# Bringing each expert's token rows in through a DRAM buffer and transposes instead of selection matmuls

## The edit

The rows of all tokens are written once, right after routing, to a new DRAM buffer `slot_in`, each to the places of its two experts, with four indirect DMAs issued by GpSimd. Before each later expert, GpSimd loads that expert's 96 or 64 rows of 4 KB to SBUF (`e_rows`, in `o_scratch`), and TensorE turns them with eight transposes (`gather_turn`) at the point where it gathered before. The first expert is gathered as before. `slot_in` is filled once in layer 0, with eight DMAs of 0.39 MB. VectorE no longer makes a selection for the seven later experts and no longer works out `r_where`; it works out the write places `slot_w` and, for the last expert alone, `last_place`.

```diff
...
+        slot_w = sb("slot_w", [P, 4], I32)
...
+        last_place, last_w = stat[:, 56:58], stat[:, 58:60]
...
+        e_rows = o_scratch[0:CAP].rearrange("p a n -> p (a n)")
+        slot_in, slot_out = (io[name].rearrange("(r d) -> r d", d=D) for name in ("slot_in", "slot_out"))
         NO_SLOT = E * CAP
-        sel = take(768, NS, CAP)
-        r_prod, r_where = take(560, NS, E, E), take(688, NS, E)
+        sel = mixed[:, 0:NS * P].rearrange("p (s n) -> p s n", s=NS)[:, :, 0:CAP]
...
                 if layer == 0:
+                    for j in range(E):
+                        pool.dma_start(io["slot_in"][j * CAP * D:(j + 1) * CAP * D].rearrange("(p n) -> p n", p=P), mixed[:])\
+                            .then_inc(slots_zeroed, 16)
                     pool.dma_start(io["slot_out"][(E - 1) * CAP * D:E * CAP * D].rearrange("(p n) -> p n", p=P), mixed[:])\
                         .then_inc(slots_zeroed, 16)
...
-            pool.wait_ge(slots_zeroed, 16 * (3 + N_SHORT))
+            pool.wait_ge(slots_zeroed, 16 * (E + 3 + N_SHORT))
+            pool.wait_ge(slots_ready, 1)
+            pool.wait_ge(h_rows, NS)
+            for s in range(NS):
+                for k in range(2):
+                    g.indirect_dma_start(slot_in, bass.IndirectOffsetOnAxis(ap=slot_w[:, 2 * s + k:2 * s + k + 1].bitcast(U32), axis=0),
+                                         row[:, s, :], None).then_inc(slots_in, 16)
+            pool.wait_ge(slots_in, 64)
+            def load_rows(at):
+
+                lo, n = RANK_AT[at] * CAP, 32 * TILES_AT[at]
+                pool.dma_start(e_rows[0:n], slot_in[lo:lo + n, :]).then_inc(rows_in, 16)
+
+            load_rows(1)
             for at in range(1, E):
+                if at + 1 < E:
+                    pool.wait_ge(gather_done, at + 1)
+                    load_rows(at + 1)
                 pool.wait_ge(y_copied_act, at + 1)
                 pool.wait_ge(y_copied_dve, at + 1)
                 lo, tiles = RANK_AT[at - 1] * CAP, TILES_AT[at - 1]
@@ -768,9 +788,6 @@
                     rows = slot_out[lo:lo + 32 * tiles, QUARTER * q:QUARTER * q + QUARTER].rearrange("(t n) c -> n t c", n=32)
                     pool.dma_start(rows, e_y[32 * q:32 * q + 32, 0:tiles]).then_inc(y_stored, 16)
             pool.wait_ge(y_stored, 64 * (E - 1))
-            pool.wait_ge(slots_ready, 1)
-            pool.wait_ge(gather_done, E)
-            pool.wait_ge(sel_w_ready, 1)
...
-            def gather(at):
-
-                rows, bank = 32 * TILES_AT[at], 0 if at else 2
-                pe.wait_ge(sel_ready, at + 1)
-                if at:
-                    pe.wait_ge(hid_ready, DENSE_BLOCKS + TILE_AT[2 * at - 1] + 1)
+            def gather():
+
+                pe.wait_ge(sel_ready, 1)
                 for s in range(NS):
                     pe.wait_ge(h_rows, s + 1)
                     for kt in range(KT):
-                        ins = mm(ps[:, bank + kt // 4, P * (kt % 4):P * (kt % 4) + rows], row[:, s, P * kt:P * kt + P],
-                                 sel[:, s, 0:rows], start=(s == 0 and kt % 4 == 0), stop=(s == NS - 1), skip_group_check=True)
+                        ins = mm(ps[:, 2 + kt // 4, P * (kt % 4):P * (kt % 4) + CAP], row[:, s, P * kt:P * kt + P],
+                                 sel[:, s, :], start=(s == 0 and kt % 4 == 0), stop=(s == NS - 1), skip_group_check=True)
+                ins.then_inc(gather_done, 1)
+
+            def gather_turn(at):
+
+                rows = 32 * TILES_AT[at]
+                pe.wait_ge(rows_in, 16 * at)
+                pe.wait_ge(hid_ready, DENSE_BLOCKS + TILE_AT[2 * at - 1] + 1)
+                for kt in range(KT):
+                    ins = turn(ps[:, kt // 4, P * (kt % 4):P * (kt % 4) + rows], e_rows[0:rows, P * kt:P * kt + P],
+                               ident[0:rows, 0:rows])
                 ins.then_inc(gather_done, 1)
...
                             if e + 1 < E:
-                                gather(e + 1)
+                                gather_turn(e + 1)
...
-                        for s in range(NS):
-                            link(v.tensor_tensor(r_prod[:, s], r_at, mid(moe_pos[:, s, 0:E], E), ALU.mult))
-                            link(v.tensor_reduce(r_where[:, s, :], r_prod[:, s], AX, ALU.add))
...
-                    def select(at):
-
-                        rank = RANK_AT[at]
-                        where = r_where[:, :, rank:rank + 1] if at else moe_pos[:, :, 0:1]
-                        if at:
-                            dve.wait_ge(gather_done, at)
-                        v.tensor_tensor(sel, mid(iota[:, 0:CAP], NS), where.to_broadcast([P, NS, CAP]), ALU.is_equal)\
+                    def select():
+
+                        v.tensor_tensor(sel, mid(iota[:, 0:CAP], NS), moe_pos[:, :, 0:1].to_broadcast([P, NS, CAP]), ALU.is_equal)\
                             .then_inc(sel_ready, 1)
...
                                 ins = v.tensor_scalar(sel_w[:, s, t, :].rearrange("p (q n) -> p q n", q=4), mid(places[:, t, :], 4),
-                                                      r_where[:, s, E - 1:E], last_w[:, s:s + 1], ALU.is_equal, ALU.mult)
+                                                      last_place[:, s:s + 1], last_w[:, s:s + 1], ALU.is_equal, ALU.mult)
...
                         link(v.tensor_scalar(flag, flag, float(CAP), None, ALU.is_ge))
+                        link(v.tensor_scalar(other, iota[:, 0:4], float(P), c("pos")[:, 1:2], ALU.mult, ALU.add))
+                        link(v.scalar_tensor_tensor(other, other, float(NO_SLOT), raw, ALU.add, ALU.subtract))
+                        link(v.tensor_tensor(other, other, flag, ALU.mult))
+                        v.tensor_tensor(slot_w[:], raw, other, ALU.add).then_inc(slots_ready, 1)
                         of_token(mask, mid(r_at[:, E - 1, :], NS))
                         link(v.tensor_tensor(mask, mask, flag, ALU.max))
                         link(v.tensor_scalar(other, raw, -1.0, float(NO_SLOT), ALU.mult, ALU.add))
                         link(v.tensor_tensor(other, other, mask, ALU.mult))
-                        v.tensor_tensor(slot_r[:], raw, other, ALU.add).then_inc(slots_ready, 1)
+                        link(v.tensor_tensor(slot_r[:], raw, other, ALU.add))
+                        of_last(last_place, moe_pos[:, :, 0:E])
                         of_last(last_w, moe_w[:, :, 0:E])
...
-                    dve.wait_ge(slots_zeroed, 16 * (3 + N_SHORT))
-                    select(0)
+                    dve.wait_ge(slots_zeroed, 16 * (E + 3 + N_SHORT))
+                    select()
...
-                        if n % 2 == 0 and n + 2 < N_HALVES:
-                            select(n // 2 + 1)
...
+    io["slot_in"] = nc.dram_tensor("slot_in", ((slots + 4 * P) * d,), F32, kind="Internal").ap()
...
```

More of the change, by code:

```diff
@@ L304, in hybrid_step @@
         r_last = take(536, NS, E)
-        last_w = stat[:, 58:60]
+        last_place, last_w = stat[:, 56:58], stat[:, 58:60]
         f_y = take(0, NS, D)
@@ L312, in hybrid_step @@
         e_y = mixed[:].rearrange("p (t n) -> p t n", t=TILES)
-        slot_out = io["slot_out"].rearrange("(r d) -> r d", d=D)
+        e_rows = o_scratch[0:CAP].rearrange("p a n -> p (a n)")
+        slot_in, slot_out = (io[name].rearrange("(r d) -> r d", d=D) for name in ("slot_in", "slot_out"))
         NO_SLOT = E * CAP
-        sel = take(768, NS, CAP)
-        r_prod, r_where = take(560, NS, E, E), take(688, NS, E)
+        sel = mixed[:, 0:NS * P].rearrange("p (s n) -> p s n", s=NS)[:, :, 0:CAP]
         sel_w = o_scratch[:].rearrange("p a n -> p (a n)")[:, 0:NS * TILES * P].rearrange("p (s t n) -> p s t n", s=NS, t=TILES)
@@ L399, in hybrid_step @@
         y_half, xs_added = sem("y_half"), [sem("xs_added_0"), sem("xs_added_1")]
-        slots_zeroed, slots_ready, y_stored, y_back, y_joined = (
-            sem("slots_zeroed"), sem("slots_ready"), sem("y_stored"), sem("y_back"),
+        slots_zeroed, slots_ready, slots_in, rows_in, y_stored, y_back, y_joined = (
+            sem("slots_zeroed"), sem("slots_ready"), sem("slots_in"), sem("rows_in"), sem("y_stored"), sem("y_back"),
             sem("y_joined"))
@@ L1253, in route @@
                 keep_busy(6, 2)
-                gather(0)
+                gather()
             def logit_parts(s):
```

## The computation

```python
def moe_swiglu(h, router, wg, wu, wd):
    logits = (h @ router).astype(jnp.float32)
    top_v, top_i = lax.top_k(logits, TOP_K)
    w = jax.nn.softmax(top_v, axis=-1)
    gate = jnp.sum(jax.nn.one_hot(top_i, N_EXPERTS, dtype=jnp.float32) * w[..., None], axis=-2).astype(h.dtype)
    y = jnp.zeros_like(h)
    for e in range(N_EXPERTS):
        y = y + gate[..., e:e + 1] * swiglu(h, wg[e], wu[e], wd[e])
    return y
```

## Where the time went without the edit

| | us |
|---|---|
| median of 3 runs | 1561.75 |
| lowest and highest | 1559.35, 1564.46 |
| the profiled execution's own time | 1561.75 |
| span of the profile | 1559.8 |
| TensorE busy (matmuls) | 1475.7 (95%) |
| VectorE, ScalarE, GpSimd busy | 301.1, 160.7, 111.9 |
| DMA traffic | 482.47 MB, mean 309 GB/s |

### Profiler output for the unedited kernel

The page is one execution under the profiler, slowest core; times in us unless marked ns, Lnnn a source line. Parts: engine busy times, 40 slices in busy tenths (PEclk is TensorE's granted clock), DMA queues, the critical chain, the costliest instruction groups (busy, mean ns, idle before and its releaser), DMA issues.

```text
span 1559.8 us, 31178 instructions
## 1 busy us (share of the span) xinstructions
PE 1475.7 (95%) x14236; PEld 825.6 (53%) x14237; DVE 301.1 (19%) x657; ACT 160.7 (10%) x374; POOL 111.9 (7%) x187
## 2 busy tenths in 40 slices
PE   3999899999999998999999999999999979999995
PEld 0877447777777774454534544334445423343443
DVE  0246421000013475131110100101101000110132
ACT  1212231000002123210000000000000000000000
POOL 6032103000000230000000000000000000000100
PEclk7999899999999999999999999999999999999998
DMA  9647746544435376579999999999999999999991
GB/s 335 209 150 280 296 160 192 162 162 147 140 118 166 130 281 234 216 301 392 403 372 417 399 415 417 416 416 416 416 416 416 415 417 417 416 416 416 416 399 70
DMA packets 118995, 482.47 MB, mean 309 GB/s; under 512 B 10118, under 2 KB 55846, under 8 KB 112710
## 3 DMA queue, kind: packets, MB, share of 16 engines
q1 hardware_dynamic: 113436, 469.32, 77.2%
q0 software_dynamic: 5424, 11.12, 2.1%
HBM read 475.38 MB, written 5.02 MB: 308 GB/s over the span
## 4 chain that ended last, share of the span: by engine, by line
PE 75%; DMA 13%; DVE 5%; SPq 4%; ACT 2%; issue 1%; POOL 0%; DVEq 0%; POOLq 0%
PE ps L1331 24%; PE ps L1369 14%; DMA arena<-in_moe_w_up 11%; PE ps L1191 9%; PE ps L853 7%; PE ps L1199 4%; SPq L551 4%; PE ps L1157 4%; PE ps L801 3%; PE ps L1301 2%; DMA arena<-in_w_mod 1%; PE ps L835 1%; PE ps L1171 1%; PE ps L1179 1%; DVE o_scratch L1785 1%
## 5 line engine op out<-in xcount | busy, mean ns | idle before, releaser
L1331 PE MATMUL ps<-arena,scratch 128*32 128x448 f32 x5632 | 540.2, 542 | 21.0 <-DMA arena<-in_moe_w_up 15.4
L1331 PEld LDWEIGHTS ps<-arena,scratch 128*32 128x32 f32 x5632 | 185.9, 110 | 367.8 <-issue 318.0
L1369 PE MATMUL ps<-arena,scratch 128*32 128x256 f32 x4928 | 271.2, 379 | 0.7 <-DMA arena<-in_moe_w_down 0.7
L1369 PEld LDWEIGHTS ps<-arena,scratch 128*32 128x32 f32 x4928 | 159.7, 110 | 111.1 <-issue 3.8
L853 PE MATMUL ps<-arena,hT 128*128 128x256 f32 (+1 forms) x704 | 153.5, 376 | 0.0
L1191 PE MATMUL ps<-hT,arena 128*128 128x256 f32 x640 | 141.1, 379 | 0.0
L853 PEld LDWEIGHTS ps<-arena,hT 128*128 128x128 f32 x704 | 130.6, 190 | 17.8 <-issue 1.1
L2114 DVE TENSOR_TENSOR scratch<-scratch,ps 128x448 f32<-128x448 f32 x44 | 27.3, 621 | 573.1 <-ACT scratch L1660 573.1
L1191 PEld LDWEIGHTS ps<-hT,arena 128*128 128x128 f32 x640 | 121.6, 190 | 24.2 <-issue 8.6
L1660 ACT ACTIVATE scratch<-ps 128x448 f32<-128x448 f32 x44 | 24.0, 545 | 584.4 <-PE ps L1331 584.4
L769 POOL DMA_DIRECT2D slot_out<-mixed x28 | 15.1, 546 | 781.0 <-ACT mixed L1650 780.8
(11 more groups left out here) (378 smaller groups left out, 817.9 us busy)
## 6 DMA issues: line engine op xcount, KB each, us to landing
arena<-in_moe_w_gate SPq DMA_DIRECT2D x128, 896.0 KB, 24.1
arena<-in_moe_w_up SPq DMA_DIRECT2D x128, 896.0 KB, 24.1
arena<-in_moe_w_down SPq DMA_DIRECT2D x128, 896.0 KB, 23.8
arena<-in_w_mod SPq DMA_DIRECT2D x48, 1024.0 KB, 6.2
arena<-in_w_in SPq DMA_DIRECT2D x20, 1024.0 KB, 6.9
arena<-in_ffn_w_gate SPq DMA_DIRECT2D x11, 1024.0 KB, 5.3
arena<-in_ffn_w_up SPq DMA_DIRECT2D x11, 1024.0 KB, 8.0
arena<-in_ffn_w_down SPq DMA_DIRECT2D x11, 1024.0 KB
```

The source lines that it names most:

```text
L1331: ins = mm(ps[32 * g:32 * g + 32, 2 * t + w, 0:GW], e_h[:, kt, 32 * t:32 * t + 32], moe_slot((kind, n, kt))[:, GW * g:GW * g + GW], start= ...
L1369: ins = mm(y_part(q, t), e_hidT[n % 2][:, t, 32 * r:32 * r + 32], moe_slot(("down", n, j))[:, QUARTER * i:QUARTER * i + QUARTER], start=(n ...
```

## Expected

The prediction took the weight stream at 416 GB/s to set the end of the expert stage. It summed 1561.75 + 4.4 for five row loads - 1.5 for catching up to about 1564.7 us, and expected 1564.5 us, between 1556 and 1572.

## On the chip

The kernel now needs 0.73% more time.

The changed kernel takes 1574.01 us (median of 8 runs, 1569.57 to 1580.55) against 1562.03 us for the kernel before, measured beside it. The ratio, over all executions of both, is 1.0073 (95% interval 1.0055 to 1.0089): 0.7% or about 11.4 us slower (the two medians are 12.0 us apart). The profiled execution has a span of 1573.8 us.

What follows compares the result with a forecast made beforehand.

Steps and rivals of the forecast that it cites:

- the limit: Expert stage: the end is the landing of a late moe_w_up page from the 416 GB/s weight stream, plus fixed work.
- TensorE's saving: Expert stage: some 18.5 us less TensorE work, off the path after 900 us; about 1.5 us of catching up counted.
- the row loads are never waited for: Expert stage: no stall on row loads expected, as each has an expert's time, over 70 us.
- the fill costs nothing that shows: Layer 0: the initial fill of 3.1 MB meets DMA engines at 2% a little later; counted as nothing.
- the price of a row load: Expert stage: the five later reads, 1.8 MB at 416 GB/s, displace weights, +4.4 us.
- the writes and the first two reads vanish in unused room before 900 us: Expert stage, 700 to 900 us: 10 us of unused stream takes the writes and first two reads, at no cost.
- The forecast's other side: Expert stage: TensorE's order matters more, a third of 18.5 us comes through, traffic in gaps, 1555.5 us; faster had 0.17.

## Afterwards

### Why the prediction was right about the limit and wrong about the price

The prediction was 1564.5 us (1556 to 1572); the kernel took 1574.01 us, outside the range. **The main cause of the loss: the expert stage ends with the last page of a weight stream that keeps the DMA engines busy all the time, at 416 GB/s, and the seven loads of token rows push that stream back.** With six of the seven row loads left out, and all else of the change in place, the kernel took 1562.79 us against 1563.60 us for the kernel before (ratio 0.9999, interval 0.9980 to 1.0019): the loss was gone. What is left there are the indirect writes of the rows, which cost about 3 us, and TensorE's shorter work, which gives about as much back. In the changed kernel the last packet of weights starts 854.3 us into the stage, and 844.3 us into it in the kernel before: 10.0 us, the whole difference of the two stages.

The expert stage, from its first gate matmul to its last down matmul, in one profile of each variant, and the ratio of the kernel times over all executions:

| variant | stage, us | ratio to before |
|---|---|---|
| before | 853.6 | 1 |
| changed | 863.6 | 1.0073 |
| changed, six of seven row loads left out | 853.1 | 0.9999 |
| changed, indirect writes left out | 859.9 | 1.0038 |
| changed, both left out | 850.1 | 0.9979 |
| old gathers with fill, writes and loads beside them | 865.0 | 1.0076 |
| changed, row loads of the same bytes on 128 partitions | 856.8 | 1.0027 |
| changed, row loads issued by ScalarE | 863.4 | 1.0064 |

**Right: TensorE's saving is nearly all off the path.** The prediction took 18.5 us of TensorE work away and counted 1.5 us of it. Each gather fell from 3.74 to 0.81 us, about 20 us in seven, and yet, with the traffic held the same, the stage with the transposes was only 1.4 us shorter than with the old gathers (863.6 against 865.0 us, a difference too small for one profile each). With nearly all the traffic out it was 3.5 us shorter than before. TensorE's idle time from 900 to 1500 us rose from 21 to 39 us: the saving became waiting for weights.

**Right: the row loads are never waited for, and the fill costs nothing that shows.** A load landed in at most 8.9 us, and no instruction waited for one. The fill of `slot_in`, 3.1 MB in layer 0, was put at nothing. It is in every variant of the changed kernel, and the one without the writes and six row loads, which has it, is faster than the kernel before by as much as its stage is shorter (ratio 0.9979, about 3.3 us, and 3.5 us).

**Wrong, and most of the miss: the price of a row load, taken as its bytes at 416 GB/s.** The step counted 0.95 us for 0.39 MB, and 4.4 us for five loads; the first two it put into room that the stream leaves unused. Leaving out six loads of 2.1 MB gave back 10.5 us of the stage, 1.75 us each (9.8 us with the writes out as well). The trace shows where the second half goes: for 5 us during a load the DMA engines carry 334 GB/s at an unchanged busy share, 1.0 us of stream lost beside the load's own bytes. It is the shape of the load, 96 (or 64) partitions of one 4 KB row each: the same bytes from the same buffer through the same queue, spread over 128 partitions, kept 412 GB/s in the same place and gave back 6.8 us of the stage in seven loads (ratio of the kernel times 1.0027 instead of 1.0073, intervals 1.0008 to 1.0047 and 1.0055 to 1.0089). Issued by ScalarE on a hardware queue in the old shape, the loads still dipped to 330 GB/s and the stage stayed at 863.4 us.

The single packets, from the trace's packet records, which the views don't print, say the same. In the changed kernel the 7 KB packets of weights that are in flight together with the packets of a row load take 343 to 383 ns on average, load by load, instead of a median of 275 ns over the stage. Beside a load on 128 partitions they take 276 to 283 ns. The size of the row packets is not what does it: the five long loads moved in 96 packets of 4 KB on 96 partitions and in 64 packets of 6 KB on 128, but the two short ones moved in 64 packets of 4 KB in either shape (on 128 partitions, two partitions of 2 KB to a packet), and the weights beside them took 383 and 343 ns with the rows on 64 partitions, 283 and 280 ns with the rows on 128.

A page of the Trainium skill bears on this. "SBUF — State Buffer", section "Door 1: The DMA port swizzle", says that the rate of a DMA hangs on how many of the 16 SBUF ports its partitions reach, and that partitions 0 to 63 reach only the eight even ones. By its map a 64-partition load would crowd eight ports, and a 96-partition load would put twice as much on those eight as on the others. The trace agrees in part: over the five profiled kernels with loads of the old shape, weights took 369 ns on average beside the eight loads on 64 partitions and 354 ns beside the 21 on 96, but in the changed kernel itself both the slowest and the fastest of the seven cases were beside loads on 64. No run here shows a port, and the 128-partition run also cut the bytes of each partition, from 4 to 3 or 2 KB; whether the number of partitions or the bytes on each does it was not separated.

**Wrong: the writes and the first two reads vanish in unused room before 900 us.** The room was there, and it was used: in 210 us from the fifth microsecond of the stage on, the DMA engines moved 393 GB/s before and 407 GB/s after, 2.8 MB more, close to the 3.15 MB of writes and three loads that fall in it. What the step missed is that the shorter work of TensorE pulls the stream ahead in this same room. By the packet records the weights that moved in these 210 us were 81.8 MB before and 83.5 MB with the writes and six loads left out, which is 4.0 us of stream ahead; with all the traffic in place they were 81.5 MB. With both the writes and six loads left out, the stage became 3.5 us shorter than before. The writes took 3.0 us of that with the loads out (850.1 to 853.1 us) and 3.7 us with them in (859.9 to 863.6 us). Room that both a cost and a gain need was counted for both.

Put on one after another, the parts are: 853.6 us before, less 3.5 us for TensorE's shorter work (with one row load in it), plus 3.0 us for the writes, plus 10.5 us for six loads: 863.6 us, the stage of the changed kernel. These are differences of four profiles in a row, so they add up by themselves; they show the sizes, and the sum proves nothing more. The prediction had -1.5, nothing for the writes, and +4.4 for the loads, +2.9 us in all where the stage grew by 10.0.

**The forecast's other side did not come.** It said that a third of TensorE's 18.5 us might come through, for 1555.5 us. Even with nearly all of the traffic taken away, only 3.5 us did.

The rest of the span's difference in the profile of the changed kernel, 2.8 us ahead of the expert stage, is not the fill: that profile was 1.8 us ahead of the kernel before at 577 us, and lost 6.4 us in the 20 us that follow, where the granted clock was 0.66 in the window from 580 to 600 us and had been 1.00 before. Of the seven profiled kernels with the fill, this one and the one with the old gathers had 0.66 there, two had 0.83 and three 1.00, among them the one with all the added traffic whose loads ScalarE issues. So the drop does not go with the change each time; why it comes in some executions stays open.

### What to carry to other kernels

When the chain of waits crosses a stream of DMAs again and again while the DMA engines are busy all the time, work taken off TensorE turns into waiting, and bytes added to the stream are paid: price a trade of matmuls for DMA traffic by the stream first. Price an added load by its shape too, and look at the GB/s of the few microseconds around such a load, not only at its bytes. Unused room in a stream can be spent once: if a saving elsewhere would have drawn on it, added traffic in it is not free.

### What the runs showed of the hardware

A load of 0.39 MB that covers 96 partitions with 4 KB each took the DMA rate from 416 to about 334 GB/s for 5 us when GpSimd issued it (software queue), and to 330 when ScalarE did (hardware queue). Six loads, four like it and two of 0.26 MB on 64 partitions, cost 1.75 us each of a stream that kept the DMA engines busy, where the same bytes on 128 partitions moved at 412 GB/s. Beside a load on 96 or 64 partitions the 7 KB packets of weights took 343 to 383 ns in the changed kernel, beside one on 128 partitions 276 to 283 ns, also where both moved 64 packets of 4 KB. The loads were not held up themselves: they landed in 7.8 to 8.9 us, ahead of weight pages that took about 24 us in their own queue.
